# Attention of a two-block transformer: gate groups side by side, normalising one pair later, modulation steps in other places

**Profile.** The page is one execution under the profiler, slowest core; times in us unless marked ns, Lnnn a source line. Parts: engine busy times, 40 slices in busy tenths (PEclk is TensorE's granted clock), DMA queues, the critical chain, the costliest instruction groups (busy, mean ns, idle before and its releaser), DMA issues.

```text
span 2913.7 us, 29678 instructions
## 1 busy us (share of the span) xinstructions
PE 2583.7 (89%) x9800; PEld 1738.4 (60%) x9800; DVE 1466.8 (50%) x3150; ACT 907.8 (31%) x2250; POOL 991.1 (34%) x1040
## 2 busy tenths in 40 slices
PE   8899888977887979999879998989887999979999
PEld 6567733533433536677535555657355788867888
DVE  2621666788766544423567777777638100172000
ACT  2250143534534221431334444422433200132000
POOL 0000366666666640000466666666620000000000
PEclk9999999998999999999999999999998999989999
DMA  5464799999999983664899999999962344422444
GB/s 225 173 259 180 286 392 376 411 393 364 350 359 380 403 357 118 232 240 176 329 367 411 420 420 406 413 414 421 420 255 73 105 155 152 151 87 88 158 148 155
DMA packets 187297, 817.50 MB, mean 281 GB/s; under 512 B 20593, under 2 KB 22657, under 8 KB 154129
## 3 DMA queue, kind: packets, MB, share of 16 engines
q0 software_dynamic: 148784, 549.31, 47.7%
q1 hardware_dynamic: 38368, 266.35, 24.5%
HBM read 814.54 MB, written 1.05 MB: 280 GB/s over the span
## 4 chain that ended last, share of the span: by engine, by line
PE 47%; POOL 23%; issue 11%; DVE 10%; DMA 4%; another core or an unknown queue 4%; ACT 1%; ACTq 0%; DVEq 0%; POOLq 0%; SPq 0%
PE work L607 43%; POOL arena L565 11%; POOL arena L590 11%; PE acc L607 4%; DMA arena<-experts_down,arena 3%; DVE arena L1675 2%; DVE arena L1513 1%; DVE arena L1590 1%; PE work L681 1%; DVE small L1513 1%; DMA arena<-experts_up,arena 1%; DVE mx L1525 1%; DVE arena L1524 0%; DMA ring<-stream 0%
## 5 line engine op out<-in xcount | busy, mean ns | idle before, releaser
L607 PE MATMUL acc<-arena 128*128 128x512 f32 x1860 | 903.8, 627 | 182.8 <-issue 91.1
L1675 DVE SCALAR_TENSOR_TENSOR arena<-arena,acc 128x1024 f32<-128x1024 f32 x512 | 617.7, 1220 | 350.3 <-DMA arena<-experts_down,arena 213.4
L607 PE MATMUL work<-arena,ring 128*128 128x256 f32 x3460 | 762.6, 382 | 27.7 <-ACT arena L1443 14.5
L590 POOL DMA_INDIRECT arena<-experts_down,arena x512 | 489.9, 957 | 777.6 <-DVE arena L1659 598.2
L607 PEld LDWEIGHTS acc<-arena 128*128 128x128 f32 x1860 | 355.7, 199 | 656.9 <-issue 602.7
L607 PEld LDWEIGHTS work<-arena,ring 128*128 128x128 f32 x3460 | 661.6, 192 | 132.6 <-issue 34.5
L565 POOL DMA_INDIRECT arena<-experts_up,arena x512 | 493.9, 965 | 362.8 <-remote 155.2
L607 PE MATMUL work<-h,ring 128*128 128x256 f32 x1440 | 334.8, 392 | 13.3 <-issue 11.3
L607 PEld LDWEIGHTS work<-h,ring 128*128 128x128 f32 x1440 | 278.6, 196 | 67.8 <-issue 25.9
L607 PE MATMUL work<-lent,ring 128*128 128x256 f32 x992 | 230.6, 383 | 13.2 <-issue 13.2
L1242 ACT ACTIVATE arena<-arena 128x2 f32<-128x2 f32 x256 | 51.8, 202 | 610.0 <-issue 401.7
(11 more groups left out here) (235 smaller groups left out, 1690.7 us busy)
## 6 DMA issues: line engine op xcount, KB each, us to landing
ring<-stream SPq DMA_DIRECT2D x252, 1024.0 KB
arena<-experts_down,arena POOLq DMA_INDIRECT x512
arena<-experts_up,arena POOLq DMA_INDIRECT x512
arena<-na_bias POOLq DMA_DIRECT2D x2, 2048.0 KB, 14.7
arena<-consts POOLq DMA_DIRECT2D x1, 2392.0 KB
lent<-consts POOLq DMA_DIRECT2D x2, 1024.0 KB
arena<-consts POOLq DMA_DIRECT2D x1, 1816.0 KB
x<-x_in SPq DMA_DIRECT2D x1, 1024.0 KB, 5.6
```

Source lines behind the costliest of these rows:

```text
L590: pool.indirect_dma_start(down[:, (l * PICKS + n) % ROWS, :], None, experts[2 * l], bass.IndirectOffsetOnAxis(ap=expert[:, n:n + 1], axis=0))\
L607: ins = nc.tensor.matmul(o, w, r, start=start, stop=stop, **kw)
L1675: ins = v.scalar_tensor_tensor(row, row, 1.0, tok, ALU.mult, ALU.mult, accum_out=dot[:, n:n + 1])
```

**Starting point.**

| | before |
|---|---|
| median of 3 runs | 2913.44 us (2913.01 to 2919.21) |
| profiled execution | 2915.54 us, span 2913.7 us |
| TensorE busy | 2583.7 us, 89% |
| VectorE / ScalarE busy | 1466.8 us, 50% / 907.8 us, 31% |
| TensorE in the first attention, 101.16 to 205.54 us | busy 100.64 of 104.38 us, clock 0.98 |
| TensorE in the second attention, 1166.86 to 1272.43 us | busy 102.13 of 105.57 us, clock 0.97 |
| TensorE around the third attention, 2215 to 2260 us | busy 28.96 of 45.00 us, VectorE 33.50 |

**Computes.**

```python
# first block, a layer
proj = h @ w_in
oa = neighbourhood_attention(qa, ka, va, na_rpb)      # 8 heads, a bias, no sink
ob = sliding_window_gqa(qb, kb, vb, swa_sink)         # 8 heads, a mask and a sink logit
gates = jax.nn.sigmoid((gl.reshape(B, S, N_BRANCH, D_MODEL) + gate_bias))
merged = gates[:, :, 0] * (oa @ w_branch_na) + gates[:, :, 1] * (ob @ w_branch_swa)
x = x + merged @ w_out
x = x + peer_ffn(rms_norm(x, norm_ffn[l]), ...)       # top 16 of 128 x 128 experts, 8 heads

# second block, a layer
mod = jnp.split(sc @ w_mod[l] + b_mod[l], 6, axis=-1)
attn = attend_query_blocks(q, jnp.concatenate([kc, k], axis=1), jnp.concatenate([vc, v], axis=1))
conv = conv_module(p[..., OFF_C:OFF_P], dw_w, dw_b, ln_g, ln_b, w_pw)
```

**Change tried.** The order of an attention goes from G0, T, S, G1, O for each pair to T, S, G (both gate groups), O. ScalarE does the exponentials of the next pair ahead of the copies of the transposes, where before it did those of the second next pair behind the copies of the outputs. VectorE does all four first scores before it normalises anything, and normalises a pair in its own round, ahead of the scores of the second next one, no longer one round earlier. Modulation steps go beside every second gate group only (8 where there were 16), and 4 each (before 1, 2, 3 and 2) at the norm, at the rotation (now ahead of it, before behind it), at the merge and at the second norm. The first turn of the modulation's row moves from the branches to the end of the attention, and its copy to before the attention.

```diff
-MOD_NORM, MOD_HEADS, MOD_MERGE, MOD_FFN = 1, 2, 3, 2
-MOD_UNITS = range(N_GATE)
+MOD_NORM, MOD_HEADS, MOD_MERGE, MOD_FFN = 4, 4, 4, 4
+MOD_UNITS = range(0, N_GATE, 2)
...
     def attention(name, units, beside=None):
         for kind, p in attention_order(units // 2):
-            if kind in "STO":
+            if kind != "G":
                 add(name + kind, 2)
             elif beside:
-                add(beside)
+                add(beside, 2)
...
     for p in range(pairs):
-
-        steps.append(("G0", p))
         steps.append(("T", p))
         if p + PAIRS_AHEAD < pairs:
             steps.append(("S", p + PAIRS_AHEAD))
-        steps.append(("G1", p))
+        steps.append(("G", p))
         steps.append(("O", p))
...
@@ TensorE, attention
-                    if kind in ("G0", "G1"):
-                        if beside:
-                            u = pair[int(kind[1])]
+                    if kind == "G":
+                        for u in pair if beside else ():
                             group(bank(beside, u)[:, 0:T], KD, lambda k: h1[:, k, :], True)
                             if u in MOD_UNITS:
                                 more(1)
@@ TensorE, layer of the first block
+                mod_steps(MOD_HEADS)
                 for j in range(3):
...
                     mm(b[:, 0:w], k1("rot1"), src[:, 0:w], inc=bank_full)
-                mod_steps(MOD_HEADS)
                 attention(f"att{l}", units1(l), prob, prob_t, (f"rotated{l}", 3, f"val{l}", TT),
                           f"gate{l}", mod_steps)
+                mod_turn(0)
...
-                    if j == 0:
-                        mod_turn(0)
                 mod_steps(MOD_MERGE)
@@ ScalarE, attention
-                def gate_of(u):
-                    if beside:
-                        b = A.full(beside, u)
-                        A.free(f(gates[:, u, :], b[:, 0:T], ACT.Copy), beside, u)
-                for u in range(2 * PAIRS_AHEAD):
+                for u in range(2):
                     exps(u)
                 for p in range(len(units) // 2):
                     pair = (2 * p, 2 * p + 1)
-                    gate_of(2 * p)
+                    for u in pair:
+                        if u + 2 < len(units):
+                            exps(u + 2)
                     for u in pair:
                         b = A.full(f"{name}T", u)
                         A.free(f(prob_t_[:, u % 2, :], b[:, :], ACT.Copy), f"{name}T", u)
-                    gate_of(2 * p + 1)
+                    for u in pair if beside else ():
+                        b = A.full(beside, u)
+                        A.free(f(gates[:, u, :], b[:, 0:T], ACT.Copy), beside, u)
                     for u in pair:
                         base, nq = units[u]["base"], len(units[u]["q"])
                         b = A.full(f"{name}O", u)
                         A.free(f(units[u]["o"], b[base:base + HD, 0:nq * P], ACT.Copy), f"{name}O", u)
-                    for u in pair:
-                        if u + 2 * PAIRS_AHEAD < len(units):
-                            exps(u + 2 * PAIRS_AHEAD)
@@ ScalarE, layer of the first block
+                mod_copy(0)
                 attention(f"att{l}", units1(l), prob, prob_t, f"gate{l}")
-                mod_copy(0)
                 mod_copy(1)
@@ VectorE, attention
-
                 for u in range(2 * PAIRS_AHEAD):
-                    if u == 2 * PAIRS_AHEAD - 1:
-                        normalise(0)
-                        normalise(1)
                     score(u)
                 for p in range(len(units) // 2):
-                    for u in (2 * p + 2, 2 * p + 3):
-                        if u < len(units):
-                            normalise(u)
+                    for u in (2 * p, 2 * p + 1):
+                        normalise(u)
                     for u in (2 * p, 2 * p + 1):
                         if u + 2 * PAIRS_AHEAD < len(units):
                             score(u + 2 * PAIRS_AHEAD)
```

**Effect.** Change in run time: +3.2%.

The changed kernel takes 3007.56 us (median of 8 runs, 3002.79 to 3010.24) against 2913.62 us: 3.2% slower, ratio 1.0316 (95% interval 1.0305 to 1.0328). That is 94 us more, about twice the forecast 47. TensorE has the same number of matmuls (9800), but the share of its time in which it works fell from 89% to 87%.

The account below looks back on a forecast made before the run. TensorE sets the time in the first attention, without a gap, so idle stretches count in full: 17.5 us per layer, 35 in all, plus 12 in the last attentions, +47 us, 2960 us, between 2935 and 2985.

Parts of the forecast that it names:

- Gate groups behind ScalarE's exponentials: First two attentions: gate groups wait for ScalarE's copy of the transposes, 3.2 us for three pairs, 2.1 for two, 14 per layer.
- The slow clock behind those waits: First two attentions: clock drops of TensorE after the gate groups' waits may add 2 us per layer.
- The modulation steps: Moved steps outside the attention: three at the norm cost 1.5 us, one at the merge 2, two before the second norm 2.
- Two steps hidden at the rotation: Before the rotation, in each of two layers: two of the moved modulation steps hide, at no cost.
- The start of the attention: First two attentions: scores start 1 us earlier, 3.7 us stay outstanding at the first pair, seven modulation steps leave (-7.2).
- The last two attentions: Normalising comes behind the next scores and six convolution taps, in two pairs ahead of waiting transposes: about 6 us each, 12 in all.
- The strongest way to the other side: Exponentials slip into the gate groups and moved steps fill idle time at norm and rotation: about 2905 us; faster 0.03.

**Why the forecast had the direction and missed the size.**

The change made the kernel 94 us slower, 3007.56 us in place of 2913.62. Runs with one half of the change each show two causes, priced by the ratios: the new orders of the four attentions cost 67 us (2982.65 against 2916.28 us), the new places of the modulation steps 27 us (2945.66 against 2916.28 us). Taken out of the changed kernel one at a time, the waits of the gate groups were worth 37 us, the late normalising in the last two attentions 21, and the blocks of the steps outside the attentions 45; against these stands what the steps that left the attentions gave back, about 9 us in each of the two. That leaves some 9 us of the 94 that have no run of their own. The forecast was 47 us; it had the wait of the gate groups right, and its failed step is the price of the moved steps, 5.5 us per layer outside the attentions where 21.6 and 21.5 were measured, because four steps in a row empty the ring.

**Gate groups behind ScalarE's exponentials: right.** The forecast said that a gate group must wait for the copy of the transposes, which stands behind the next pair's exponentials, 2.1 us for two pairs and 3.2 for three, 14 us per layer. Measured: 1.94 us twice and 3.24 to 3.25 three times, 13.6 us per layer. With the copies put ahead of the exponentials the changed kernel took 2973.22 us, 37 us less by the ratios, and these waits are not in its trace. It is a matter of PSUM banks: the four are used in turn, the gate group comes four places behind the transposes, and so the copy of the transposes has to be done first.

**The slow clock behind those waits: too small.** I allowed 2 us per layer. Of the three waits of 3.25 us in the first layer, the gate group behind one ran in 3.72 us, at a granted clock of 1.00; those behind the other two took 5.41 us (for one of them 0.55 was granted over the first 3.4 us), and so did the one behind the first wait of 1.94; the second layer has three such groups as well. The Trainium skill, "TensorE: Matmul & The Clock Gate", Part 1, says that the array has two clocks, 1.2 and 2.4 GHz, and falls to the lower one when it has been idle. The trace agrees: a share near 0.5 is the lower level, and each of these slow gate groups stands behind a gap, though not each gap has one behind it. Three times 1.7 us make 5 us, and the attentions of the two layers lose 15.4 and 14.7 us where I had 12.

**The modulation steps: the term that was mis-sized most.** I put the moved steps at 5.5 us per layer outside the attention: two hidden at the rotation, and 1.5 to 2 us at each of the other places. Measured, the stretches outside the attention lose 21.6 and 21.5 us per layer, 32 us more than forecast in all, and two thirds of my miss. At the merge the price was right (2.2 and 2.1 us for 2). At the norm and the projections behind it it was 8.8 and 10.5 for 1.5, at the rotation 3.5 for nothing, at the second norm 7.1 and 5.4 for 2. I counted a step as 1.06 us of TensorE. But a step reads a whole 1 MB block, and the ring has four: of four steps in a row three find their block, and the fourth needs the one that takes the place of the block used just before the steps. At the rotation that block was free at 97.84 us, its transfer was issued at 99.07, and TensorE had it at 103.83, 6.0 us later, while the three steps took 2.78: a wait of 3.20 us. At the norm of the first layer three waits of 3.48, 0.75 and 0.64 us stand in a row. I had read the wait of 2.75 us before the output projection, in the trace of the kernel before, as a matter of the merge. It stands behind three steps in a row, and the block after them is the fourth: 234.74 us, where the steps start, to 240.87, where that block is used, are 6.1 us, as at the rotation. That it is the supply of blocks is shown by the kernel whose 16 steps per layer outside the attention multiply by constants in SBUF: as many matmuls in the same places, and 2964.89 us in place of about 3008. Its first projection starts at 20.59 us; in the kernel before, with one step there and not four, it started at 21.14. That run takes 32 blocks off the DMA engines as well, so by itself it does not part the wait for one block from the load; in the trace at the rotation the engines moved nothing from 97.5 to 99.2 us and 414 GB/s from 101 to 103, so there the wait is a transfer's start and the transfer itself, with no other transfer ahead of it.

The transfer itself, from 99.07 to 103.83 us, is 4.8 us. The Trainium skill, "DMA: Bandwidth & Descriptors", section "Anatomy of one DMA — SWDGE (gpsimd) path", gives a transfer about 2.0 us of fixed time and its bytes at 436 GB/s, fitted on transfers from GpSimd; an estimate for 1 MB by that page is 4.4 us. These transfers come from the SyncE queue, and the trace's 4.8 us, counted to the first matmul that uses the block, come out near it.

**Two steps hidden at the rotation: wrong.** I took the steps to fill time in which TensorE waits there anyway. The four steps now stand ahead of the rotation matmuls, and the fourth ends at 105.8 us because of its block, so the rotation and the first scores come 3.5 us later in both layers. The idle time itself was there: with steps that read constants, the stretch from the end of the values to the first scores took 12.0 us with four steps in it, 12.1 before and 15.6 in the changed kernel. What failed is the wait for the fourth block.

**The start of the attention: nearly right.** I expected the first transposes to come late (they wait 6.24 us for probabilities) and the scores behind them 1 us sooner than before. They came 0.4 us sooner, counted from the first scores. The forecast let seven steps leave the attention for 7.2 us; the change takes out eight of 16, and they gave back 9.0 us: with the orders alone changed, and so with eight steps more in it, the first attention took 128.8 us from first scores to last output matmul, against 119.8 in the changed kernel.

**The last two attentions: right in kind, too small.** I counted 6 us each, with normalising late for two pairs. The trace of the changed kernel shows three waits for probabilities of 5.97, 6.30 and 5.42 us in the third attention. The first stood there before too, with 4.95 us; the other two are the pairs I meant, which had waited nothing and 1.31 and 0.98 us. The third and fourth attention lose 8.8 and 8.9 us. With VectorE's old order put back in these two the kernel took 2989.10 us, about 21 us less by the ratios. What I left out is a loop, as the trace shows it (no run takes it out alone): VectorE ran dry for 3.48 us waiting for TensorE's scores, which stood behind the transposes, which waited for VectorE.

**The strongest way to the other side** was that exponentials slip into the gate groups and the moved steps fill idle time. The exponentials did not slip: in the trace the copies of the transposes stand behind them, in the order of ScalarE's list. Idle time was there to fill, as the run with constants shows, but not for steps that each need a fresh block.

**What to carry to other kernels.**

Price filler work by what it reads, not only by what it computes: count the blocks that stand ready, and set the time of the next transfer against the time in which the filler uses one. Spread over full stretches, one block at a time, a step costs about its 1.06 us (eight steps were worth 8.7 to 9.0 us in the first attention); four in a row cost a wait of over 3 us. Where results go through few banks in turn, list for each group which copy frees its bank and what stands ahead of that copy on its engine: a few lines in another order on ScalarE were worth 37 us here. And put the work that another engine waits for ahead of the work that nobody waits for (taps of a convolution), or the two engines can wait for each other in turn.

**What the runs showed of the hardware that was not expected.**

A block of 1 MB from the SyncE queue took 4.8 us from issue to use with only the blocks requested after it beside it (99.07 to 103.83 us; 221 GB/s in the stretch from 97.8 to 103.8), and 6.0 us from the release of its place. The DMA engines moved nothing until 99.2 us and reached 414 GB/s only between 101 and 103. Gaps of the same length had different effects on TensorE's clock: behind a gap of 3.24 us sixteen rows took 3.72 us, behind one of 3.25 us 5.41. The projections behind the emptied ring took 47.38 us, at a granted clock of 0.95, where they took 45.16 at 1.00.
